# Eight-core diffusion block: convolution mean and norm spread over the far steps, sums of a far block behind the near tiles, modulation chunks in the far part, half of the out projection ahead of the state outputs

## Chip, cores and metric

One Trainium2 chip, all 8 cores, one program per core with its own tokens and no exchange between them. The metric is the device time in microseconds of the slowest core, as the median of several executions. The core's engines are TensorE (PE), VectorE (DVE), ScalarE (ACT), GpSimd (POOL) and the DMA queues, of which SyncE (SP) issues nearly all.

## The reference

One layer of a diffusion backbone over 1024 latent and 128 context tokens of 1024 features, float32 throughout:

```python
h = _rmsnorm(x, p['norm1_g'][l]) * (1.0 + sc1) + sh1        # sh, sc, g from silu(cond) @ ada_w + ada_b
z = h @ p['w_in'][l]                                        # 512 ssm, 256 pool, 2 x 256 conv
y_ssm, finals = _ssm_mixer(u_ssm, h0_f, h0_b, p, l)         # bidirectional diagonal complex scan, gelu, GLU
y_pool = _pool_mixer(u_pool, p, l)
y_conv = _conv_mixer(u_conv, p, l)                          # GLU, depthwise width 31, LayerNorm, silu
y = jnp.concatenate([y_ssm, y_pool, y_conv], axis=-1) @ p['w_out'][l]
x = x + g1 * y
h2 = _rmsnorm(x, p['norm2_g'][l]) * (1.0 + sc2) + sh2
f = (jax.nn.silu(h2 @ p['ffn_w1'][l]) * (h2 @ p['ffn_w3'][l])) @ p['ffn_w2'][l]
return x + g2 * f, finals
```

A last RMSNorm follows, and the final states of the context scan are also returned.

## The kernel before

Each core produces 128 latent and 16 context tokens (144 columns, `TOK`). Because the scan runs over all latents in both directions, a core also works out the input projection of the 7 other blocks of 128 latents (the far blocks, `FAR`), only as far as their sum into a state at its own edge.

The program is written out by hand, one instruction stream per engine, joined by semaphores; the order in each stream is the order of its calls. The stages:

*Near part* (to about 105 us). `ada` makes the first third of the modulation from 8 weight chunks. `z_win` and `z_near` are the input projection of the own window and of the own and context tokens; `z_out` on ACT brings each `z_near` tile out and stores it to DRAM, from where `u_in` on SP reads it back in another layout. `far_squares(i)` and `far_mean(i)` sum the squares of far block i for its norm; ACT takes the root (`far_root`). `shift_parts` and `shift_sum` carry the modulation shift through the weights, `w_scale` scales the weights in place, `wb_turn(0..15)` transposes the state's input weights, brought out by `wb_out` on ACT.

*Far part* (to about 239). For each i, TensorE runs `z_far(i)` (8 matmuls of 128 x 512 over k), `weigh(i)` (tokens by powers of lambda), and `gather` and `gather_turn` on what VectorE made. VectorE runs `far_values(i)` (tile `u`, the normed projection), `products(i)`, `far_step(i)`, `positions(i)` (position added to block i, two ahead), and in between the `taps` of the depthwise convolution (31 taps on 2 tiles, line 1375), `output_weights`, and the own `scan`. `far_in(i)` on SP loads block i into one of two buffers once `z_far(i - 2)` is done. The convolution's LayerNorm takes its mean (`conv_mean`) ahead of far step 2 and its variance (`conv_var`) in it. `lag_kernels` makes a Toeplitz kernel that goes to DRAM (`kb_dram`) and is read back by 16 DMAs of 128 KB (`toeplitz` on SP, lines 343 to 351) into `toep`; `bblk`, one of its operands, is made on GpSimd.

*Tail* (239 to 284). `outputs_of_inputs(m)` (by `toep`) and `outputs_of_states(m)` make the scan's output in PSUM, ACT applies gelu, VectorE transposes; then the GLU product (L866), the out projection (`out_half`, L852: 4 of the 8 k-tiles of an output tile, k 4 to 7 being pool and convolution, k 0 to 3 the scan's part), the residual `x1` on VectorE (L1582), `xg` on GpSimd and the sum of squares (L875).

*FFN* (284 to the end). `up_raw`, `up` and `down` over 22 tiles of 128 hidden columns.

Weights come as 67 chunks of 1 MB (`chunk(i)`) into a ring of 8 slots. `SLOT` says which chunk goes where; slots 4 to 7 lie over `lam`, which `weigh` reads until the last far block. SP issues chunks in the order written and waits for each slot's last use. In the modulation's second part (`AT_ADA2`, 16 chunks) only slots 0 and 1 are used in turn, 2 and 3 holding the input projection's weights until the last `z_far`. Chunks `AT_GLU` (1) and `AT_OUT` (4) follow, then the 33 of the FFN.

```python
SLOT = [i % FRING for i in range(N_ADA1)] + [0, 1, 0, 2, 3] + [(1 + i) % 2 for i in range(N_ADA2)] + [2, 3, 1, 0, 2]
        def far_in(i):
            if i >= 2:
                sp.wait_ge(sem("zf_done"), i - 1)
        far_in(2)
        ada2 = AT_ADA2
        chunks(ada2 + 2, ada2 + 3)
```

`ada(i)` on TensorE waits for its chunk and frees its slot; the order of its calls around `z_far(0)` is `ada(ada2)`, `ada(ada2 + 1)`, `wb_turn` 2 to 5, `z_far(0)`, `wb_turn` 6 to 15, `z_far(1)`, `weigh(0)`, `pool_linear`, `chunk_states` 0 to 7, mean of the convolution, `ada(ada2 + 2)`, `ada(ada2 + 3)`.

## Time and profile before

| | us |
|---|---|
| Median of 3 runs (lowest, highest) | 422.31 (421.61, 424.19) |
| Profiled execution | 425.01 |
| Its span, core 0, the slowest | 423.4 |
| Spans of the 8 cores | 409.4 to 423.4 |
| PE, DVE, ACT, POOL busy on core 0 | 357.5, 227.2, 106.1, 37.1 |

The profile is one execution on the slowest core. A group line names the source line, engine and operation, output and inputs, and count. A float32 matmul call stands as two MATMUL records, so `x16` is 8 calls (a transpose stands as one). In a timeline each row is a start, a duration to the last end, and in brackets the idle time before it with what ended it. PEclk is the TensorE clock that was granted, 1.00 being 2.4 GHz.

### The profile page before, as it was taken

To read this page: it belongs to the slowest core of one execution; us is meant where nothing else is said; L and a number is where in the kernel's file an instruction comes from. 1 tells how busy PE (TensorE), PEld (TensorE's weight loads), DVE (VectorE), ACT (ScalarE), POOL (GpSimd) and SP (SyncE) were. 2 spreads that over 40 slices of the span, in tenths; PEclk is the share of its full clock that TensorE was granted. 3 is DMA by queue.
4 is the path that set the end of the run, shared out by engine and by line. 5 is a ranking of instruction groups with operands and counts; after the bars stand their busy time and mean duration, and the time that the engine had idled before them with its cause. 6 is when DMAs were issued, how large, how long until landed. Compare 5 with 4: busy or idle time off the path is not lost.

```text
span 423.4 us, 8750 instructions; the slowest of 8 cores (409.4 to 423.4 us)
## 1 busy us (share of the span) xinstructions
PE 357.5 (84%) x3330; PEld 277.2 (65%) x3330; DVE 227.2 (54%) x492; ACT 106.1 (25%) x241; POOL 37.1 (9%) x52
## 2 busy tenths in 40 slices
PE   0285899867999999989968289589999999999993
PEld 0120798753658444535434259589999999999993
DVE  2869999999699989996776722103200000000014
ACT  3230734338325202242050323102100000000024
POOL 0300067040000000000001001312000000000000
PEclk9995699969999999989999779969999999999997
DMA  7999993411170654516999939987777777774001
GB/s 187 322 330 329 322 328 133 117 23 37 42 258 4 215 188 154 193 48 250 113 244 160 317 113 306 311 302 255 256 272 293 254 262 284 255 260 184 0 2 57
DMA packets 24217, 84.48 MB, mean 200 GB/s; under 512 B 7280, under 2 KB 13424, under 8 KB 15472
## 3 DMA queue, kind: packets, MB, share of 16 engines
q1 hardware_dynamic: 23024, 82.91, 63.0%
q10 hardware_dynamic: 1152, 1.02, 0.7%
q8 instruction: 27, 0.44, 0.4%
q14 instruction: 14, 0.11, 0.1%
HBM read 82.28 MB, written 1.64 MB: 198 GB/s over the span
## 4 chain that ended last, share of the span: by engine, by line
PE 52%; DVE 28%; DMA 9%; issue 7%; ACT 3%; DVEq 1%; POOL 1%; SPq 0%; ACTq 0%; POOLq 0%
PE banks L915 17%; PE banks L926 9%; PE banks L619 5%; DMA ring<-in_weights 4%; PE banks L902 4%; DMA xW<-in_x 3%; DVE pS L1295 2%; DVE prod L1399 2%; PE banks L852 2%; PE banks L502 2%; DVE ptmp L1294 2%; DVE pS L1294 2%; PE banks L640 2%; PE banks L733 2%; PE banks L521 1%
## 5 line engine op out<-in xcount | busy, mean ns | idle before, releaser
L915 PE MATMUL banks<-h,ring 128*128 128x144 f32 x576 | 72.0, 286 | 0.0
L915 PEld LDWEIGHTS banks<-h,ring 128*128 128x128 f32 x576 | 71.2, 190 | 0.0
L1615 DVE TENSOR_TENSOR fT<-gs,banks 128x144 f32<-128x144 f32 x18 | 5.5, 304 | 99.5 <-ACT gs L1217 99.5
L619 PE MATMUL banks<-ring,xf 128*128 128x512 f32 x112 | 49.6, 596 | 0.0
L926 PE MATMUL banks<-fT,ring 128*128 128x144 f32 x320 | 40.8, 286 | 0.0
L926 PEld LDWEIGHTS banks<-fT,ring 128*128 128x128 f32 x320 | 39.9, 190 | 0.0
L619 PEld LDWEIGHTS banks<-ring,xf 128*128 128x128 f32 x112 | 20.7, 190 | 23.4 <-issue 23.4
L502 PE MATMUL banks<-ring,condT 128*2 128x512 f32 x192 | 26.9, 679 | 4.7 <-DMA ring<-in_weights 4.7
L1217 ACT ACTIVATE gs<-banks 128x144 f32<-128x144 f32 x18 | 5.3, 292 | 99.9 <-PE banks L915 99.9
L521 PE MATMUL banks<-sq,ones_d 128*128 128x336 f32 x16 | 7.4, 615 | 18.7 <-ACT sq L1085 18.4
L577 PE MATMUL banks<-xW,ring 128*128 128x208 f32 x96 | 19.9, 365 | 0.0
L640 PE MATMUL banks<-lam,u 128*32 128x256 f32 x320 | 19.8, 398 | 0.0
L1375 DVE SCALAR_TENSOR_TENSOR cacc<-va,pv,cacc 128x176 f32<-128x176 f32 x60 | 19.1, 394 | 0.0
L577 PEld LDWEIGHTS banks<-xW,ring 128*128 128x128 f32 x96 | 17.8, 205 | 1.1 <-issue 1.0
L1399 DVE TENSOR_TENSOR prod<-banks,brow 128x1024 f32<-128x1024 f32 x14 | 16.5, 1219 | 3.0 <-PE banks L640 1.5
L521 PEld LDWEIGHTS banks<-sq,ones_d 128*128 128x128 f32 x16 | 3.5, 253 | 22.1 <-issue 22.1
L502 PEld LDWEIGHTS banks<-ring,condT 128*2 128x2 f32 x192 | 4.3, 87 | 19.9 <-issue 19.4
L589 PE MATMUL banks<-xW,ring 128*128 128x256 f32 x64 | 17.2, 430 | 0.0
L852 PE MATMUL banks<-ymp,ring 128*128 128x144 f32 x64 | 10.6, 318 | 6.9 <-DMA ring<-in_weights 6.7
L902 PE MATMUL banks<-xg,ring 128*128 128x146 f32 x128 | 16.3, 287 | 0.0
L902 PEld LDWEIGHTS banks<-xg,ring 128*128 128x128 f32 x128 | 16.1, 189 | 0.0
L589 PEld LDWEIGHTS banks<-xW,ring 128*128 128x128 f32 x64 | 13.7, 218 | 2.8 <-issue 0.6
(246 smaller groups left out, 531.6 us busy)
## 6 DMA issues: line engine op xcount, KB each, us to landing
ring<-in_weights SPq DMA_DIRECT2D x67, 1024.0 KB, 7.9
xf<-in_x SPq DMA_DIRECT2D x7, 512.0 KB, 3.8
toep<-kb_dram SPq DMA_DIRECT2D x16, 128.0 KB, 10.4
brow<-in_rows SPq DMA_DIRECT2D x3, 512.0 KB, 26.8
xW<-in_x SPq DMA_DIRECT2D x1, 1344.0 KB, 12.3
kc<-in_consts SPq DMA_DIRECT2D x1, 818.0 KB, 7.3
out_tokens<-res SPq DMA_DIRECT2D x2, 288.0 KB, 2.3
...
```

The costliest lines, as they stand in the source:

```text
L502: last = mm(B[7][32 * q:32 * q + 2, :], condT[:, k, :], ring[SLOT[i]][:, 512 * q:512 * q + 512], start=(k == 0), stop=(k == KT - 1))
L577: last = mm(B[t][:, 0:WIN], w_tile(i, 8 * (t % 2) + k), xW[:, k, 0:WIN], start=(k == 0), stop=(k == KT - 1))
L589: last = mm(B[m % 2][:, 0:2 * P], w_tile(i, 8 * (m % 2) + k), view(xW, k * NEAR + C_OWN, [[WIN - C_OWN, 2], [1, P]]), start=(k == 0), stop ...
L619: last = mm(B[i % 2][:, :], xf[i % 2][:, k, :], w_rows(k), start=(k == 0), stop=(k == KT - 1))
L640: last = mm(bv(2, 256 * pg, [[1, 256]], 32 * j, 32), uf[i % 2][t_][:, 32 * q:32 * q + 32], lam[:, t_, q, :, :], start=(t_ == 0), stop=(t_ ...
L852: last = mm(B[O_BANK[m % 4]][:, 0:TOK], w_tile(i, 8 * (m % 2) + k), rhs, start=(k == 4), stop=(k == 3))
L902: last = mm(B[f][:, RAW * e:RAW * e + RAW], w_tile(i, KT * e + k), xg[:, k, :], start=(k == 0), stop=(k == KT - 1))
L915: last = mm(B[f % 4][:, TOK * e:TOK * e + TOK], w_tile(i, KT * e + k), h2[:, k, :], start=(k == 0), stop=(k == KT - 1))
L926: last = mm(B[4 + m // 3][:, TOK * (m % 3):TOK * (m % 3) + TOK], w_tile(i, KT * e + m), fT[f % 4][:, :], start=(f == 0 and m % 3 == 0), st ...
L1294: step(TT(view(ptmp, 0, [[NPAIR * n, 2], [n, NPAIR], [1, n]]), by(1), src(True), ALU.mult), TT(dst, by(0), src(False), ALU.mult))
L1375: tapped = STT(cacc[j][:, :], src, w, cacc[j][:, :], ALU.mult, ALU.add)
L1399: TT(view(prod[r], 0, [[256, 4], [P, 2], [1, P]]), bv(2, 0, [[256, 4], [P, 2], [1, P]]), view(brow[g % 2], r * 4 * P, [[P, 4], [0, 2], [1, ...
```

## The change

On TensorE, `z_near(3)` and `shift_parts` come ahead of `far_squares(1)`, and `ada(ada2)` ahead of `shift_sum`; PSUM banks are dealt anew (`W_BANK`, `G_BANK`, `O_BANK`; `shift_sum` goes to bank 4). On ACT a Sqrt table is loaded ahead of the first far squares. The 16 chunks of the modulation's second part are used earlier: two behind `z_far(0)`, two ahead of and two behind `chunk_states`, and two in each far step 2 to 5, none behind; SP issues them in that order. Its rows (`mod_row`, `mod_turn`, `modulation`) move with them into the far part. The convolution's taps split 4, 10, 17 around `far_values(0)`, `far_values(1)` and `products(0)`; its mean is taken in far step 2, its variance in 3, the scaling in 4. `bblk` is cleared by GpSimd at the start and filled by ACT in far step 3. The 16 Toeplitz loads are issued by GpSimd. `AT_GLU` and three out chunks are issued at the last `z_far`, the fourth (now in slot 4) and FFN chunks at the last `weigh`. The k 4 to 7 halves of output tiles 0 to 2 go ahead of `outputs_of_states`, into one PSUM bank, the others behind the states and behind the GLU; `x1` of the first three tiles waits for all three.

```diff
-SLOT = [i % FRING for i in range(N_ADA1)] + [0, 1, 0, 2, 3] + [(1 + i) % 2 for i in range(N_ADA2)] + [2, 3, 1, 0, 2]
-SLOT += [4, 5, 6, 7, 3, 1, 0, 2] * (-(-(NCHUNK - AT_FFN) // FRING))
+SLOT = [i % FRING for i in range(N_ADA1)] + [0, 1, 0, 2, 3] + [(1 + i) % 2 for i in range(N_ADA2)] + [2, 3, 1, 0, 4]
+SLOT += [5, 6, 7, 2, 3, 1, 0, 4] * (-(-(NCHUNK - AT_FFN) // FRING))
...
-            if SLOT[i] >= RING and AT_FFN <= i < AT_FFN + FRING:
+            if i >= AT_GLU and SLOT[i] >= RING and SLOT[i] not in SLOT[AT_GLU:i]:
...
-        def toeplitz(lo, hi):
...
-        chunks(ada2 + 2, ada2 + 3)
-        for i in range(3, FAR):
+        chunks(ada2 + 2, ada2 + 3, ada2 + 4, ada2 + 5)
+        far_in(3)
+        chunks(ada2 + 6, ada2 + 7, ada2 + 8, ada2 + 9)
+        for i in range(4, FAR):
             far_in(i)
...
                 rows_in(2)
-            chunks(ada2 + 2 * i - 2, ada2 + 2 * i - 1)
-        toeplitz(0, CH // 2)
-        chunks(ada2 + 12, ada2 + 13)
-        toeplitz(CH // 2, CH)
-        sp.wait_ge(sem("zf_done"), FAR)
+            chunks(ada2 + 2 * i + 2, ada2 + 2 * i + 3)
+        chunks(AT_GLU, AT_OUT, AT_OUT + 1, AT_OUT + 2)
         for c0, n, o in ((C_OWN, OWN, 0), (C_OCTX, OCTX, OWN)):
             sp.dma_start(view(xres, o, [[TOK, KT], [1, n]]), dview(A["x"], c0, [[KT * NTOK, P], [NEAR, KT], [1, n]])).then_inc(sem("xres_in"), 16)
-        chunks(ada2 + 14, ada2 + 15, AT_GLU, AT_OUT)
+        chunks(AT_OUT + 3, AT_FFN, AT_FFN + 1, AT_FFN + 2)
         sp.wait_ge(sem("finals"), 2)
         sp.dma_start(O["states"], fins[:, :, :]).then_inc(sem("outputs"), 16)
-        chunks(AT_OUT + 1, AT_OUT + 2, *range(AT_FFN, AT_FFN + FRING - RING), AT_OUT + 3, *range(AT_FFN + FRING - RING, NCHUNK))
+        chunks(*range(AT_FFN + 3, NCHUNK))
...
+        nc.gpsimd.memset(bblk[:, :, :, :], 0.0).then_inc(sem("bblk"), 1)
...
-        pool.wait_ge(sem("bb_made"), 2)
-        step(nc.gpsimd.memset(bblk[:, :, :, :], 0.0))
-        for par in range(2):
-            nc.gpsimd.tensor_copy(view(bblk, 16 * par, [[32, 2 * Q], [1, HD]], 64 * par, 64),
-                                  view(bb, 0, [[HD, 2 * Q], [1, HD]], 64 * par, 64)).then_inc(sem("bblk"), 1)
-            pool.wait_ge(sem("bblk"), par + 1)
+        pool.wait_ge(sem("kb_out"), 64)
+        pool.wait_ge(sem("taps"), 2)
+        for s in range(CH):
+            for par in range(2):
+                nc.gpsimd.dma_start(view(toep, par * P, [[2 * P, NPAIR], [1, P]], 16 * s, 16),
+                                    dview(kb_dram, par * 16 * rk + (CH - 1 - s) * HD, [[rk, 16], [32 * rk, NPAIR], [1, P]])).then_inc(sem("toep_in"), 16)
...
         far_mean(0)
+        z_near(3)
+        shift_parts()
         far_squares(1)
-        z_near(3)
+        ada(ada2)
+        shift_sum()
+        wb_turn(0)
+        wb_turn(1)
         far_mean(1)
-        shift_parts()
-        wb_turn(0)
-        shift_sum()
-        wb_turn(1)
-        ada(ada2)
         ada(ada2 + 1)
...
         z_far(0)
+        ada(ada2 + 2)
+        ada(ada2 + 3)
         for c in range(6, 16):
...
         pool_linear()
+        ada(ada2 + 4)
+        ada(ada2 + 5)
         for c in range(8):
             chunk_states(c)
-        pe.wait_ge(sem("taps"), 2)
-        pe.wait_ge(sem("v_evac"), 8)
-        channel_mean(cacc, "conv_mean")
         far_squares(2)
-        ada(ada2 + 2)
-        ada(ada2 + 3)
+        ada(ada2 + 6)
+        ada(ada2 + 7)
         for i in range(2, FAR):
...
             if i == 2:
+                pe.wait_ge(sem("taps"), 2)
+                pe.wait_ge(sem("v_evac"), 8)
+                channel_mean(cacc, "conv_mean")
+            if i == 3:
                 pe.wait_ge(sem("dev_sq"), 2)
...
             if i + 1 < FAR:
-                ada(ada2 + 2 * i)
-                ada(ada2 + 2 * i + 1)
+                ada(ada2 + 2 * i + 4)
+                ada(ada2 + 2 * i + 5)
+        mod_turn(2, 4)
         gather(FAR - 2)
...
         weigh(FAR - 1)
-        ada(ada2 + 12)
-        ada(ada2 + 13)
         pe.wait_ge(sem("toep_in"), 256)
         outputs_of_inputs(0)
-        pe.wait_ge(sem("mod"), 2)
+        pe.wait_ge(sem("mod"), 3)
         outputs_of_inputs(2)
...
         gather_turn(FAR - 1)
-        outputs_of_states(0)
-        outputs_of_states(1)
-        outputs_of_states(2)
-        ada(ada2 + 14)
-        ada(ada2 + 15)
-        pe.wait_ge(sem("y_rows"), 2)
-        outputs_of_inputs(3)
-        mod_turn(2, 6)
-        outputs_of_states(3)
...
         pe.wait_ge(sem("mixed"), 4)
+        pe.wait_ge(sem("ada_row"), 3)
+        for m in range(3):
+            out_half(m, range(4, KT))
+        outputs_of_states(0)
+        outputs_of_states(1)
+        outputs_of_states(2)
+        pe.wait_ge(sem("y_rows"), 2)
+        outputs_of_inputs(3)
+        outputs_of_states(3)
         pe.wait_ge(sem("y_rows"), 6)
-        for m in range(2):
-            out_half(m, range(4, KT))
...
-        for m in range(2, 4):
+        pe.wait_ge(sem("y_rows"), 8)
+        for m in range(4, 6):
...
         for m in range(KT):
+            if m >= 6:
+                out_half(m, range(4, KT))
+            out_half(m, range(4)).then_inc(sem("o_done"), 1)
             if m >= 4:
-                pe.wait_ge(sem("x1_made"), 2 * (m - 3))
-                out_half(m, range(4, KT))
-            if m >= 2:
-                sum_squares(1, m - 2)
-            out_half(m, range(4)).then_inc(sem("o_done"), 1)
-        sum_squares(1, KT - 2)
+                sum_squares(1, m - 4)
+        for m in range(KT - 4, KT - 1):
+            sum_squares(1, m)
...
         def up_raw(f):
...
             pe.wait_ge(*arrived(i))
+            pe.wait_ge(sem("x1_made"), 2 * (5 + f))
...
+        table_for(ACT.Sqrt)
         far_squares(0)
...
         far_squares(1)
+        z_out(2)
         far_root(0)
-        z_out(2)
-        keep_sums(1)
         z_out(3)
-        far_root(1)
         act.wait_ge(sem("bb_made"), 2)
...
         A_(bpart[:, :], B[4][:, :], ACT.Copy, scale=32.0).then_inc(sem("bpart"), 1)
+        keep_sums(1)
         for k in range(4):
             w_scale(k)
+        far_root(1)
         act.wait_ge(sem("shift_sum"), 1)
         for k in range(4, KT):
...
+            if i == 3:
+                for j in range(2):
+                    act.wait_ge(sem("dev"), j + 1)
+                    A_(lnq[j][:, :], cacc[j][:, :], ACT.Square).then_inc(sem("dev_sq"), 1)
                 act.wait_ge(sem("conv_var"), 1)
                 A_(lnr[:, :], B[4][:, 0:CW], ACT.Sqrt, scale=D / 256, bias=eps[:, 0:1]).then_inc(sem("ln_root"), 1)
+            if i == 2:
+                mod_row(1)
+            if i == 3:
+                act.wait_ge(sem("bblk"), 1)
+                for par in range(2):
+                    A_(view(bblk, 16 * par, [[32, 2 * Q], [1, HD]], 64 * par, 64),
+                       view(bb, 0, [[HD, 2 * Q], [1, HD]], 64 * par, 64), ACT.Copy).then_inc(sem("bblk"), 1)
+            if i == 6:
+                mod_row(2)
             if i == 4:
-                mod_row(1)
...
-        state_weights(0)
         window(4, va[:, 1, :])
         positions(1)
+        state_weights(0)
         state_weights(1)
...
         state_weights(3)
-        taps(0, 6)
+        taps(0, 4)
         far_values(0)
-        taps(6, 14)
         positions(2)
-        taps(14, 24)
+        taps(4, 14)
         far_values(1)
-        taps(24, TAPS)
         dve.wait_ge(sem("zn_done"), 4)
...
         products(0)
+        taps(14, 24)
+        positions(3)
+        taps(24, TAPS)
         dve.wait_ge(sem("gated"), 2)
...
         output_weights(0)
-        positions(3)
-        dve.wait_ge(sem("conv_mean"), 1)
-        for j in range(2):
-            STT(cacc[j][:, :], B[4][:, 0:CW], -D / 256, cacc[j][:, :], ALU.mult, ALU.add).then_inc(sem("dev"), 1)
         output_weights(1)
...
             far_values(i)
+            if i == 6:
+                modulation(1, 4)
             if i < 5:
...
             products(i - 1)
-            if i == 2:
+            if i == 4:
                 dve.wait_ge(sem("ln_root"), 1)
...
                 positions(i + 2)
+            if i == 2:
+                dve.wait_ge(sem("conv_mean"), 1)
+                for j in range(2):
+                    STT(cacc[j][:, :], B[4][:, 0:CW], -D / 256, cacc[j][:, :], ALU.mult, ALU.add).then_inc(sem("dev"), 1)
             if i < 5:
...
                 far_step(i - 2)
-                modulation(1, 4)
                 scan(12, BL)
...
         far_step(FAR - 2)
+        modulation(2, 4)
         products(FAR - 1)
         far_step(FAR - 1)
...
-            if m == 2:
-                modulation(2, 6)
...
         for m in range(4):
...
         for m in range(KT):
-            dve.wait_ge(sem("o_done"), m + 1)
+            dve.wait_ge(sem("o_done"), max(m + 1, 3))
             for o, n, who in both:
-                STT(x1[:, m, o:o + n], B[O_BANK[m % 4]][:, o:o + n], modc[:, 2 * KT + m, who:who + 1], xres[:, m, o:o + n], ALU.mult, ALU.add).then_inc(sem("x1_made"), 1)
+                c0 = o + (TOK * m if m < 3 else 0)
+                STT(x1[:, m, o:o + n], B[O_BANK[m]][:, c0:c0 + n], modc[:, 2 * KT + m, who:who + 1], xres[:, m, o:o + n], ALU.mult, ALU.add).then_inc(sem("x1_made"), 1)
...
```

## Rows read from the trace of the kernel before

**Rows 1.** Cores: span from first to last instruction and mean granted clock.

```profile
core 0: 423.4 us, clock 0.938
```

**Rows 2.** Timeline of PE, core 0, in the tail: start, duration, instructions.

```profile
238.67 2.82 PE L733 MATMUL banks<-wc,stf 64*32 64x128 f32 x95 [5.66 <-DVE stf L1558]
...
244.93 2.93 PE L733 MATMUL banks<-wc,stf 64*32 64x128 f32 x97 [3.44 <-issue]
...
276.89 2.26 PE L852 MATMUL banks<-ymp,ring 128*128 128x144 f32 x8 [6.70 <-DMA ring<-in_weights]
...
284.20 2.23 PE L902 MATMUL banks<-xg,ring 128*128 128x146 f32 x16
```

**Rows 3.** Windows, core 0: length, busy PE, PEld, DVE, ACT, POOL, PEclk, DMA share, GB/s.

```profile
88.00:94.00 6.00, 5.83 (x27) 4.48 (x28) 5.65 (x5) 0.81 (x3) 1.93 (x2) 0.50 0.08 26
...
148.00:195.00 47.00, 43.97 (x488) 21.24 (x486) 40.94 (x69) 10.07 (x24) 0.00 (x0) 0.96 0.47 164
```

**Rows 4.** Timeline of DVE, core 0, in the far part.

```profile
119.97 6.38 DVE L1375 SCALAR_TENSOR_TENSOR cacc<-va,pv,cacc 128x176 f32<-128x176 f32 x20
...
126.59 0.75 DVE L1389 SCALAR_TENSOR_TENSOR u<-banks,rt,zshift 128x512 f32<-128x512 f32 x1 [0.17 <-DVE rt L1381]
...
148.38 0.75 DVE L1389 SCALAR_TENSOR_TENSOR u<-banks,rt,zshift 128x512 f32<-128x512 f32 x1 [0.25 <-DVE rt L1381]
...
194.56 0.75 DVE L1389 SCALAR_TENSOR_TENSOR u<-banks,rt,zshift 128x512 f32<-128x512 f32 x1 [2.06 <-PE banks L619]
```

**Rows 5.** Timeline of PE, core 1, in the tail.

```profile
236.44 4.36 PE L733 MATMUL banks<-wc,stf 64*32 64x128 f32 x192 [5.66 <-DVE stf L1558]
240.72 1.90 PE L502 MATMUL banks<-ring,condT 128*2 128x512 f32 x16
...
244.21 1.22 PE L733 MATMUL banks<-wc,stf 64*32 64x128 f32 x64
...
265.04 1.22 PE L852 MATMUL banks<-ymp,ring 128*128 128x144 f32 x8 [2.33 <-DMA ring<-in_weights]
...
269.77 2.22 PE L902 MATMUL banks<-xg,ring 128*128 128x146 f32 x16
```

**Rows 6.** Timeline of PE and ACT, core 0, around the first far blocks.

```profile
80.94 3.72 PE L589 MATMUL banks<-xW,ring 128*128 128x256 f32 x16
...
86.47 1.28 ACT L992 ACT_TABLE_LOAD   x1
...
89.19 6.29 PE L589 MATMUL banks<-xW,ring 128*128 128x256 f32 x16
...
105.44 7.03 PE L619 MATMUL banks<-ring,xf 128*128 128x512 f32 x16
112.30 4.54 PE L567 MATMUL banks<-kc,wb 128*128 128x128 f32 x40
```

**Rows 7.** Timeline of DVE and POOL, core 0, state weights and block copies.

```profile
86.59 1.82 POOL L461 COPY bblk<-bb 64x1024 f32<-64x1024 f32 x1
87.44 2.05 DVE L1342 TENSOR_TENSOR wb<-pw,wb_tmp 128x1024 f32<-128x1024 f32 x1
...
95.13 1.22 DVE L1342 TENSOR_TENSOR wb<-pw,wb_tmp 128x1024 f32<-128x1024 f32 x1
```

**Rows 8.** Timeline of the SP queue, core 0.

```profile
112.54 0.35 SPq L331 DMA_DIRECT2D xf<-in_x  x1
112.99 0.85 SPq L320 DMA_DIRECT2D ring<-in_weights  x2
...
200.88 3.76 SPq L350 DMA_DIRECT2D toep<-kb_dram  x8
```

**Rows 9.** Windows, DMA alone: length, PEclk, DMA share, GB/s.

```profile
122.00:123.00 1.00, 1.00 0.64 270
...
222.00:224.00 2.00, 0.50 1.23 115
```

**Rows 10.** Tile toep: time from a DMA's issue to its landing.

```profile
DMA to landing us min/median/max: 3.6/10.4/17.1
```

60 lines of the change are left out of this document (24 added, 36 removed).

## The prediction

> **What bounds the kernel now.** I read the comparison of cores first, then the chain of waits, then each engine's timeline. All cores run the same program, and the slowest, core 0, sets the time [rows 1]. From the first `up_raw` matmul (284.2) to the end it takes 139.2 us [rows 1, 2], TensorE full and weights arriving in time; the edit leaves that alone. So the sum is about when `up_raw` begins. Two stretches lie ahead of it.
>
> The far part (105 to 239) hangs on VectorE: from 148 to 195 it is busy 40.9 of 47 us [rows 3]. Its marks are the values of each far block, u(1) at 126.6, u(2) at 148.4, u(5) at 194.6, where it waited 2.1 for TensorE [rows 4].
>
> The tail runs from `outputs_of_states(0)` to `up_raw`: 238.7 to 284.2, 45.5 us on core 0 [rows 2]. In it lie a 3.4 us gap that nothing in the profile explains and 6.7 us in which the fourth out-projection chunk, queued behind four FFN chunks, had not landed [rows 2]. Core 1 has no such gap, waits 2.3 for the chunk and needs 33.3 us [rows 5].
>
> **The change, part by part.**
>
> *Near tiles.* `z_near(3)` moves ahead of the sums of far block 1. Now it starts at 89.2, behind a root that needs a 1.28 us table load, and takes 6.3 us for what `z_near(2)` does in 3.7, because the granted clock is 0.50 (1.2 of 2.4 GHz) after TensorE's pause [rows 3, 6]. Afterwards the table load stands ahead of the first squares, which puts `z_near(2)` 1.3 us later, to about 82.3; `z_near(3)` follows at 86 and ends near 89.7 instead of 95.5. Behind it the way to `z_far(0)` keeps its length (95.5 to 105.4, 9.9 us) plus about 0.5 for the sums and one modulation chunk put in: `z_far(0)` begins near 100.1 and, at 7.0 [rows 6], ends at 107.2 instead of 112.5. Gain 5.3.
>
> *The copies into `bblk`* go from GpSimd to ScalarE, which in the far steps is busy 10.1 of 47 us [rows 3], so they cost nothing; if that cover were gone it would be two copies, 3.6 us at GpSimd's 1.82 each [rows 7]. Removing them helps VectorE: the same product takes 2.05 beside such a copy and 1.22 without [rows 7]. About 1.5 us, put into taps that then start at 103 instead of 105.
>
> *Modulation chunks in the far part.* Here the change costs. Chunks 2 and 3 of `AT_ADA2` are issued by SP only behind `far_in(2)`, which waits for `z_far(0)` to finish. Now that is 112.5; the block and both chunks (2.5 MB) go out then [rows 8] and the transfers fall off only after 122 [rows 9], 10.4 us later. TensorE has the turns 6 to 15 and `z_far(1)` meanwhile (4.5 and 7 us [rows 6]) and uses the chunks much later. Afterwards `ada(2)` and `ada(3)` stand directly behind `z_far(0)`, the turns and `z_far(1)` behind them. So TensorE stops at 107.2 for 8 us, again briefly, and is through with `ada(3)` at 107.2 + 10.4 + 1.9 = 119.5 (two chunks take 1.90 at the full clock [rows 5], one takes that at half of it). Turns at partly lower clock, 6.5, then `z_far(1)`, 7: it ends at 133.2. u(1) comes at 133.2, not 126.6. VectorE has only the taps to 14 ahead of it and waits some 12 us.
>
> *The taps split.* 34 multiply-adds stand behind u(1) instead of 14. At 6.38 / 20 = 0.32 [rows 4] that is +6.4; the centring of the convolution (0.5) goes out to a later step. Between u(1) and u(2) lay 148.4 - 126.6 = 21.8, then 27.7. u(2) at 160.9: 12.5 late.
>
> *Norm spread, and what is given back.* Total VectorE work of the far steps is unchanged, its waits shrink: the 2.1 at u(5) and some 0.6 of later ones go, since TensorE, also later, is less so (mean and variance of the convolution, 0.4 each, are moved, not added). 12.5 - 2.7 = 9.8. The second modulation row's addition (about 0.4) is in that. States begin at 238.7 + 9.8 = 248.5.
>
> *Toeplitz loads on GpSimd's queue.* No GpSimd DMA is in this trace. Now SP issues them from 200.9 [rows 8]; afterwards they can start about 208.5 and are needed near 239.5, ahead of `gather(6)`: 31 us of room. From below: 2 MB at 115 GB/s with the engines full (share 1.23) [rows 9] is 18 us, hidden. From above: if each must land before the next starts, 16 x 3.6 (shortest landing [rows 10]) = 58 us, 27 over. I take the lower end, as SP's eight went out in 3.8 us [rows 8]. Behind them on GpSimd stands only the position sum on `xres`, wanted by `x1` 16 us after the states begin.
>
> The trace shows GpSimd and VectorE lengthening each other's work [rows 7]. The Trainium skill, SBUF — State Buffer, section "SBUF: two separate sides", says that a DMA issued from GpSimd can starve for descriptors while VectorE is in a two-port mode, and advises the SP or ACT queue. By it the loads would move toward the late end; by the row for the copies, the loss is under 1 us per instruction. It bears on the third rival.
>
> *The tail.* I start from core 1's 33.3 [rows 5]. Its wait for the chunk, 2.3, goes: `AT_GLU` and three out chunks are issued at the last `z_far`, the fourth and FFN chunks when the last `weigh` frees slots 4 to 7. Two modulation chunks go (1.9). The wait for the modulation row and its transposes goes (1.4, up to the 244.2 of the last states). Three pool-and-convolution halves go ahead of the states into an idle wait of 5.66 (3 x 1.0). 33.3 - 2.3 - 1.9 - 1.4 - 3.0 = 24.7. On a core whose states run at core 0's rate (5.75 against 4.36) +1.4, and +1.1 for `up_raw`'s stricter wait on `x1`: 27.2. Against 45.5: -18.3.
>
> **Sum.** 423.4 + 9.8 - 18.3 = 414.9 span. The profiled execution was 425.01, 1.6 outside the span, and 2.7 above the median of 422.31. On the median: 413.8, say 414.
>
> **Rivals.**
> 1. *GpSimd's loads compete.* From the last `z_far` (near 220) four 1 MB chunks and `xres` run beside them. If these go first (18 us at the rates of [rows 9]), the loads' rest, 9 us, ends near 249, 9 past need: 415 to 423. For it: the loads move slowly at full engine share. Against it: 11 us alone first. The Trainium skill, DMA: Bandwidth & Descriptors, section "Queues, rings and completion order", has each engine alternate between queues by packets; by that small packets lose more than half. Chance 0.18.
> 2. *No stop behind `z_far(0)`.* Then u(1) comes near 121.3, u(2) near 149.0; the states begin 2 us sooner than now, 422.3 - 2 - 18.3 = 402. For it: only that VectorE bounds. Against it: SP's order. 0.12.
> 3. *GpSimd issues slowly* (other side). Free up to 31 us for the 16; each microsecond more delays `gather(6)` and everything behind it. At 39.7 us (2.5 each) the gain is used up, at 44 it is over 1% slower, at 58 it is 440. 0.16.
> 4. *The tail keeps part of its loss*, as a gap of 3.4 again and the lower clock: 417 to 422. 0.08.
> The forecast itself, 409 to 418: 0.46.
>
> **How the numbers follow.** One per cent, 4.2 us, is about what a measurement can tell. Faster (under 418.1): 0.44 + 0.06 of rival 1 + 0.12 + 0.02 of rival 4 = 0.64. Same: 0.02 + 0.12 + 0.03 of rival 3 + 0.06 = 0.23. Slower: 0.13. The range, 402 to 424, leaves out most of rival 3 and the lower third of rival 2.
>
> **What would show it.** `ada(2)` waiting about 8 us for its chunk behind `z_far(0)`, with clock 0.50 after it; u(1) near 133, u(2) near 161; states near 248; no wait for a chunk between there and `up_raw`, and about 27 us of it. Wrong would be: `z_far(1)` ending before 125 (rival 2), or TensorE waiting for `toep` ahead of `gather(6)` (rivals 1 and 3).

## The result and the profile after

The changed kernel takes 425.52 us (median of 20 runs; 423.0 the lowest), the kernel before beside it 422.92 (20 runs; 419.9 the lowest). The ratio is 1.0072, 95% interval 1.0049 to 1.0096: slightly slower, within the one per cent that I called "same", and 11.7 us above the 413.8 of my sum. In some executions of either kernel some cores run at a lower granted clock; below, whole spans are compared only for cores whose mean clock is 0.93 or more, and marks ahead of the FFN are read on the half of the chip, or the cores, that ran without it (the undisturbed cores).

The cores, in the profiled execution (the columns as in [rows 1]):

```profile
core 0: 417.8 us, clock 0.946
core 1: 423.0 us, clock 0.933
core 2: 424.0 us, clock 0.937
...
core 6: 419.8 us, clock 0.943
```

Before, the eight cores lay between 409.4 and 423.4, mean 415.4. Now they lie between 417.8 and 424.0, mean 420.8. The mean core lost 5.4 us, the slowest 0.6: before, one core was far worse in the tail than the rest, and the change took its trouble away while it slowed all of them.

Where it went, as starts in us, mean over the eight cores, read from each core's timelines:

| | before | after | difference |
|---|---|---|---|
| `z_far(0)` | 104.0 | 98.7 | -5.3 |
| u(1) | 124.8 | 131.8 | +7.0 |
| u(2) | 146.6 | 159.9 | +13.3 |
| u(6) | 209.4 | 221.7 | +12.3 |
| products(6) | 226.1 | 238.8 | +12.7 |
| `outputs_of_states(0)` | 236.5 | 251.6 | +15.1 |
| `up_raw` | 276.1 | 282.1 | +6.0 |

TensorE of core 2, now the slowest, around the first far blocks (answers to [rows 6]; timeline, columns as there):

```profile
99.41 7.03 PE L609 MATMUL banks<-ring,xf 128*128 128x512 f32 x16
115.85 1.89 PE L493 MATMUL banks<-ring,condT 128*2 128x512 f32 x8 [9.41 <-DMA ring<-in_weights]
118.53 1.89 PE L493 MATMUL banks<-ring,condT 128*2 128x512 f32 x8 [0.79 <-DMA ring<-in_weights]
120.35 6.55 PE L558 MATMUL banks<-kc,wb 128*128 128x128 f32 x40
126.74 7.03 PE L609 MATMUL banks<-ring,xf 128*128 128x512 f32 x16
```

`z_far(0)` comes earlier, then TensorE stops 9.4 us for `ada(2)` and 0.8 for `ada(3)`, at a granted clock of 0.50 behind the stop (115.8 to 120.3); the turns and `z_far(1)` stand behind. SP's queue shows why, answering to [rows 8]: block and chunks go out when `z_far(0)` is through, at 106.5.

```profile
106.52 0.35 SPq L331 DMA_DIRECT2D xf<-in_x  x1
106.97 13.89 SPq L320 DMA_DIRECT2D ring<-in_weights  x4
```

VectorE of core 2, answering to [rows 4], waits 14.6 us for u(1) and then has 34 multiply-adds to do before u(2):

```profile
133.87 0.75 DVE L1390 SCALAR_TENSOR_TENSOR u<-banks,rt,zshift 128x512 f32<-128x512 f32 x1 [14.64 <-PE banks L609]
139.27 6.35 DVE L1376 SCALAR_TENSOR_TENSOR cacc<-va,pv,cacc 128x176 f32<-128x176 f32 x20
...
146.74 4.46 DVE L1376 SCALAR_TENSOR_TENSOR cacc<-va,pv,cacc 128x176 f32<-128x176 f32 x14
...
162.31 0.75 DVE L1390 SCALAR_TENSOR_TENSOR u<-banks,rt,zshift 128x512 f32<-128x512 f32 x1 [0.94 <-PE banks L609]
```

Ahead of the states a further 3 us are lost on core 2, in two parts. The first, 1.7 us, is on every core: GpSimd's two sums on `xres` run at 250.35, since `xres` has only just landed, and VectorE's instructions on `dt` beside them take 1.27 and 1.63 us for what takes 0.42 and 0.76 without. Before, on core 0, the same sums ran from 231.43 to 233.70, while VectorE was waiting anyway.

```profile
250.35 1.10 POOL L459 TENSOR_TENSOR xres<-xres,kc 128x512 f32<-128x512 f32 x1 [28.67 <-DMA xres<-in_x]
251.41 1.44 POOL L461 TENSOR_TENSOR xres<-xres,kc 128x512 f32<-128x512 f32 x1
```

```profile
250.13 0.42 DVE L1558 TENSOR_TENSOR dt<-edge,step 128x256 f32<-128x256 f32 x1
250.46 1.27 DVE L1559 TENSOR_TENSOR dt<-edge,step 128x256 f32<-128x256 f32 x1
251.84 1.63 DVE L1561 TENSOR_TENSOR dt<-dt,dt 128x256 f32<-128x256 f32 x2
```

The second part, 1.2 us, is on cores 1, 2 and 5 alone. There TensorE's granted clock is 0.50 over the last gather (244.0 to 247.0 on core 2, behind 4 us in which TensorE was busy for 0.9), and VectorE waits 3.4 to 3.6 us for `Fe`, which is made from that gather, where the five other cores, at 1.00, wait 2.3. Core 2, then core 0:

```profile
247.80 0.23 DVE L1411 TENSOR_TENSOR F<-F,Fe 128x64 f32<-128x64 f32 x1 [3.52 <-ACT Fe L998]
```

```profile
243.07 0.23 DVE L1411 TENSOR_TENSOR F<-F,Fe 128x64 f32<-128x64 f32 x1 [2.31 <-ACT Fe L998]
```

From products(6) to the states these three cores take 13.5 us and the other five 12.2 to 12.4, against 10.4 or 10.5 on all eight before.

The tail of core 2, answering to [rows 2, 5]:

```profile
254.58 4.13 PE L723 MATMUL banks<-wc,stf 64*32 64x128 f32 x174 [4.40 <-DVE stf L1564]
262.20 1.01 PE L723 MATMUL banks<-wc,stf 64*32 64x128 f32 x18 [3.49 <-issue]
...
267.95 4.08 PE L860 MATMUL banks<-yT,ring 128*128 128x144 f32 x32
...
285.35 2.16 PE L895 MATMUL banks<-xg,ring 128*128 128x146 f32 x16
```

From the states to `up_raw` it is 30.8 us, with no wait for a ring chunk. But the unexplained gap, before on two of eight cores (3.44 on core 0 [rows 2], 1.51 on core 6), is now on all eight, 2.8 to 4.5 us, and behind the same 174th record of the states on every one. A second gap of the same name, 1.3 to 2.3 us, stands in the chunk states on all eight cores, behind their 236th record (core 2: 2.06 us ahead of 148.04); before, no core has one over 0.7 us there. On core 2 it costs little, since VectorE waits only 0.94 us for `z_far(2)` behind it. The loads through GpSimd's queue cost nothing: sixteen issues in 9.06 us, and no wait for `toep`.

```profile
212.62 9.06 POOL L453 DMA_DIRECT2D toep<-kb_dram  x16 [132.72 <-DMA kb_dram<-kbp]
```

### The profile page after: what moved, and what is told of

Its sections match the earlier page's. It is cut to its first block, busy times and chain, and to the rows that moved or that the text cites. A ratio compares the mean times of both kernels' runs of the same rounds, so it can differ in the third digit from the quotient of the medians.

```text
span 424.0 us, 8745 instructions; the slowest of 8 cores (417.8 to 424.0 us)
## 1 busy us (share of the span) xinstructions
PE 357.3 (84%) x3330; PEld 277.0 (65%) x3330; DVE 227.1 (54%) x492; ACT 108.5 (26%) x244; POOL 43.0 (10%) x66
## 2 busy tenths in 40 slices
DMA packets 20632, 84.47 MB, mean 199 GB/s; under 512 B 7280, under 2 KB 9328, under 8 KB 11888
## 4 chain that ended last, share of the span: by engine, by line
PE 77%; DVE 8%; DMA 5%; issue 4%; ACT 3%; POOL 1%; DVEq 0%; SPq 0%; ACTq 0%; POOLq 0%
PE banks L908 17%; PE banks L609 11%; PE banks L919 9%; PE banks L568 4%; PE banks L895 4%; PE banks L493 4%; PE banks L630 3%; PE banks L580 3%; PE banks L838 3%; DMA xW<-in_x 3%; DMA ring<-in_weights 3%; PE banks L700 2%; PE banks L558 2%; PE banks L545 2%; PE banks L723 2%
## 5 line engine op out<-in xcount | busy, mean ns | idle before, releaser
L493 PE MATMUL banks<-ring,condT 128*2 128x512 f32 x192 | 28.5, 705 | 15.9 <-DMA ring<-in_weights 15.9
L453 POOL DMA_DIRECT2D toep<-kb_dram x16 | 9.1, 575 | 132.7 <-DMA kb_dram<-kbp 132.7
L568 PEld LDWEIGHTS banks<-xW,ring 128*128 128x128 f32 x96 | 17.6, 203 | 1.0 <-issue 1.0
L630 PEld LDWEIGHTS banks<-lam,u 128*32 128x32 f32 x320 | 10.0, 115 | 8.4 <-issue 3.1
L1390 DVE SCALAR_TENSOR_TENSOR u<-banks,rt,zshift 128x512 f32<-128x512 f32 x7 | 5.3, 751 | 17.6 <-PE banks L609 16.7
## 6 DMA issues: line engine op xcount, KB each, us to landing
brow<-in_rows SPq DMA_DIRECT2D x3, 512.0 KB, 24.3
xW<-in_x SPq DMA_DIRECT2D x1, 1344.0 KB, 12.3
```

The lines of the kernel that those rows point to most:

```text
L493: last = mm(B[7][32 * q:32 * q + 2, :], condT[:, k, :], ring[SLOT[i]][:, 512 * q:512 * q + 512], start=(k == 0), stop=(k == KT - 1))
L568: last = mm(B[t][:, 0:WIN], w_tile(i, 8 * (t % 2) + k), xW[:, k, 0:WIN], start=(k == 0), stop=(k == KT - 1))
L630: last = mm(bv(2, 256 * pg, [[1, 256]], 32 * j, 32), uf[i % 2][t_][:, 32 * q:32 * q + 32], lam[:, t_, q, :, :], start=(t_ == 0), stop=(t_ ...
```

## The experiments

Theory: three causes. (a) The modulation chunks behind `z_far(0)` stop TensorE, and VectorE then bounds what follows. (b) GpSimd's sums slow VectorE ahead of the states. (c) The gap in the states comes from the burst of four chunks that goes out there. Rivals: the taps behind u(1) are what matters; VectorE's slow instructions are hidden; the gap has nothing to do with the transfers; GpSimd's queue costs or earns something.

**The changed kernel again.** 

> The changed kernel as it is, as the measure for the three beside it on this chip. Expected as before: 0.7% above the kernel before, about 425.5 us; u(2) near 162 on the slower cores, outputs_of_states(0) 12 to 13.5 us behind products(6), a gap of about 3 us inside the states on every core.

Its cores at a clock of 0.93 or more (14 core spans): median 420.9, from 415.8 to 424.6, against 417.8 to 424.0 in the first profile; the gap 3.4 and 4.7 us on cores 0 and 1. This is the measure for the spans below. The next four experiments ran on another chip, without the changed kernel beside them, so their spans say less than their marks. For the kernel before, 21 such spans on that chip have median 418.1, and 10 on a third 415.6.

**Chunks 2 and 3 behind `z_far(1)`.**

```diff
         z_far(0)
-        ada(ada2 + 2)
-        ada(ada2 + 3)
...
         z_far(1)
+        ada(ada2 + 2)
+        ada(ada2 + 3)
         weigh(0)
```

> Only TensorE's order is changed: the chunks ada(2) and ada(3), which stood directly behind z_far(0), stand behind z_far(1). Theory (the stop for those chunks, 9.4 + 0.8 us on core 2, is what makes the far part late, and VectorE bounds it from u(1) on): z_far(1) follows the turns without a stop, u(1) comes near 120 instead of 133.9, u(2) near 148.5 instead of 162.3, products(6) near 228 instead of 241, and the whole takes about 412 us, 13 less than the changed kernel. Rival (the lateness comes from the taps put behind u(1), or the far part then waits for later chunks): u(1) early, but u(2) near 155 to 160 and the time 419 to 425.

u(1) came at 115.8 to 120.8 on the four cores of the undisturbed half, as the theory says. But u(2) came at 149.5 to 153.0. `outputs_of_states(0)` began at 242.1 to 245.1 instead of 249.7 to 254.6, and spans have median 415.7 (17, from 412.5), 2.4 us less than the kernel before on this chip. The theory's u(2) was missed by 1 to 4.5 us and its 412 by some 5; the rival's ranges were not reached. Core 6 shows what took the rest, between u(1) at 120.1 and u(2) at 153.0:

```profile
126.10 1.89 PE L493 MATMUL banks<-ring,condT 128*2 128x512 f32 x8 [3.75 <-DMA ring<-in_weights]
129.56 1.89 PE L493 MATMUL banks<-ring,condT 128*2 128x512 f32 x8 [1.57 <-DMA ring<-in_weights]
131.37 11.06 PE L700 MATMUL banks<-u,wb 128*64 128x32 f32 x256
```

```profile
142.54 0.76 DVE L1359 TENSOR_TENSOR wc_tmp<-pws,cc 128x576 f32<-128x576 f32 x1 [2.78 <-PE banks L700]
...
153.04 0.75 DVE L1390 SCALAR_TENSOR_TENSOR u<-banks,rt,zshift 128x512 f32<-128x512 f32 x1 [2.80 <-PE banks L609]
```

The next pair, 4 and 5, is requested only when 2 and 3 are used, and stopped TensorE ahead of the chunk states; VectorE waited 2.8 for those and 2.8 for `z_far(2)`. A chunk moved one place hands its stop to the next pair.

**Ten more taps ahead of u(1).**

```diff
-        taps(4, 14)
+        taps(4, 24)
         far_values(1)
...
-        taps(14, 24)
         positions(3)
```

> Ten more taps (14 to 23, 20 multiply-adds, 6.4 us) stand ahead of u(1), into the 14.6 us in which VectorE waits for TensorE, as in the kernel before. Theory (my step: 34 instead of 14 multiply-adds behind u(1) cost 6.4 us there): u(1) stays near 133.9, u(2) comes near 156 instead of 162.3 and the time is about 419. Rival (TensorE, not VectorE, bounds the stretch between u(1) and u(2), or the gain is given back later): u(2) near 160 and 423 to 425 us.

Mixed, and mostly the rival. On core 6, u(1) at 133.3 and u(2) at 161.8: the 6.4 us came back as waits of 2.2 us for the chunk states and 5.2 for `z_far(2)`. On four of the eight cores u(2) came 24.3 to 25.2 behind u(1), on the other four 27.9 to 28.4; the changed kernel has 27.7 to 28.7. Spans: median 421.9 (17). So the taps as such cost 3 to 4 us on half of the cores and nothing on the others; TensorE, stopped earlier, is right behind VectorE here. A part of TensorE's lateness is the gap in the chunk states, 2.1 us on core 6.

**GpSimd's sums later.**

```diff
         pool.wait_ge(sem("xres_in"), 32)
+        pool.wait_ge(sem("entered"), 4)
```

> GpSimd's two position sums on xres wait until VectorE has entered all states. Theory (they collide with VectorE's last products ahead of the states, 1.27 and 1.63 us for what takes 0.42 and 0.76): from products(6) to outputs_of_states(0) 11.5 instead of 13.5 us, time about 423.5, 2 us less than the changed kernel. Rival (TensorE or ScalarE ends last there, and VectorE's slow products are hidden): the stretch stays at 13.5 and the time at 425.5.

From products(6) to the states the undisturbed cores took 10.5, 10.7, 11.2 and 11.8 us, where these cores of the changed kernel took 12.2 to 13.5, and VectorE's instructions are at their short lengths again. On core 6:

```profile
247.02 0.42 DVE L1560 TENSOR_TENSOR dt<-edge,step 128x256 f32<-128x256 f32 x1
247.54 0.76 DVE L1562 TENSOR_TENSOR dt<-dt,dt 128x256 f32<-128x256 f32 x2
```

Cause (b) stands. Over all eight cores, those with TensorE at a full clock over the last gather go from 12.2 to 12.4 us to 10.5 to 10.7, so the sums are worth 1.7 us. Cores 2, 6 and 7, whose clock is again 0.50 over all or most of it, keep 11.8, 11.8 and 11.2, which is the other part; no run here takes that part away by itself. The spans do not show the gain: median 421.6 (18), on a chip whose FFN was longer (from `up_raw` to the end 140 to 143.5 us on the undisturbed cores of the four kernels run there, 139 elsewhere; over the FFN of the kernel with chunks 2 and 3 moved, core 6 has a granted clock of 0.95, the changed kernel 0.99).

**The burst later.**

```diff
+        sp.wait_ge(sem("y_done"), 3)
         chunks(AT_OUT + 3, AT_FFN, AT_FFN + 1, AT_FFN + 2)
```

> The fourth out-projection chunk and the first three FFN chunks (4 MB), which go out when the last weigh has run, wait until three of the four groups of outputs are done (y_done 3). Theory (the gap of 2.8 to 4.5 us inside the states that nothing releases is TensorE's instruction stream coming late behind full DMA rings): the gap shrinks under 1 us on every core and the time is about 422, 3 us less, unless up_raw then waits for its first chunk. Rival (the gap has nothing to do with these transfers): it stays at 3 to 4 us and the time at 425.5 or more.

The gap is 0, 0.8, 1.1 and 0 on the undisturbed cores (0.4 at most on the others), and the tail 25.8, 28.0, 28.5 and 25.8 us. No wait for a chunk at `up_raw` took its place. Core 4:

```profile
249.68 4.67 PE L724 MATMUL banks<-wc,stf 64*32 64x128 f32 x192 [4.40 <-DVE stf L1565]
254.28 0.65 PE L712 MATMUL banks<-toep,u 128*32 128x128 f32 x16
```

The trace also shows what ends the gap. The DMA queue `q8 instruction` carries packets of 16 KB, and one of them lands inside it. On core 2 of the changed kernel it goes out at 259.8 and is through at 260.75, and TensorE goes on at 262.20. Packets by queue (queue and kind: packets, MB, share of 16 engines) over that gap, 258.7 to 262.2:

```profile
q1 hardware_dynamic: 275, 1.32, 92.0%
q8 instruction: 1, 0.02, 1.7%
```

On all eight cores the gap in the states ends 1.3 to 1.6 us after this packet has landed, and in all traces of this case together, 194 gaps named "issue" of over 0.7 us, it is 1.1 to 1.6 us each time. In the changed kernel the packet goes out 4.7 to 6.3 us behind the start of the states, with the engines at a share of 0.95 to 1.03 over their first 5 us. With the burst held it goes out after 1.5 to 2.3 us, at a share of 0.01 to 0.03. On core 4 it is the only packet from 249.7 to 254.3:

```profile
q8 instruction: 1, 0.02, 1.3%
```

The median span is 420.1 (29), less of a gain than in the tail, on the same chip with the long FFN.

**Eighty small matmuls ahead of the states.**

```diff
+        pe.wait_ge(sem("e_sides"), 2 * FAR)
+        rows = kc[:, K_ROWS:K_ROWS + 32]
+        for _ in range(80):
+            mm(bv(6, 0, [[1, 32]], 0, 32), rows, rows, start=True, stop=True)
         outputs_of_states(0)
```

> The changed kernel with 80 small matmuls put into TensorE's wait ahead of outputs_of_states(0); they write a bank that is overwritten later, so the result is the same. Theory (TensorE's next block of instructions comes late behind the full rings): the gap sits at a place in the stream, so it moves 80 matmuls ahead, from behind the 174th matmul of the states to behind about the 94th, on every core, and ends no earlier than the block lands, so it may grow. Rival (it is bound to a moment, such as a collision with the transfers or with another engine's work): it stays at 261 to 262, about 8 us behind the start of the states, or behind the 174th again.

The trace records each of these matmuls twice, so the stream is shifted by 160 records, not 80. The gap moved by 158, from behind the 174th record of the states to behind the 16th, on all eight cores (the expected 94th counted each matmul once). Core 0:

```profile
247.45 5.25 PE L849 MATMUL banks<-kc 128*32 128x32 f32 x160
252.63 0.48 PE L723 MATMUL banks<-wc,stf 64*32 64x128 f32 x16
255.90 3.32 PE L723 MATMUL banks<-wc,stf 64*32 64x128 f32 x126 [2.78 <-issue]
262.26 1.92 PE L723 MATMUL banks<-wc,stf 64*32 64x128 f32 x50 [3.04 <-issue]
```

On seven of the eight a second one follows 126 records on. So the gap is bound to a place in TensorE's instruction stream and not to a moment, and the run with the burst held shows that it needs the burst: only that was changed there, and the instruction packet went out about 3 us sooner. Over the stretch with the gap of the changed kernel, 254 to 262 on core 2, the DMA share is 0.99 (359 GB/s). The trace has no row for when a packet was asked for, so where it waits, in the rings or ahead of them, stays open.

**The kernel before with the chunk's slot alone.**

```diff
-SLOT = [i % FRING for i in range(N_ADA1)] + [0, 1, 0, 2, 3] + [(1 + i) % 2 for i in range(N_ADA2)] + [2, 3, 1, 0, 2]
-SLOT += [4, 5, 6, 7, 3, 1, 0, 2] * (-(-(NCHUNK - AT_FFN) // FRING))
+SLOT = [i % FRING for i in range(N_ADA1)] + [0, 1, 0, 2, 3] + [(1 + i) % 2 for i in range(N_ADA2)] + [2, 3, 1, 0, 4]
+SLOT += [5, 6, 7, 2, 3, 1, 0, 4] * (-(-(NCHUNK - AT_FFN) // FRING))
...
-            if SLOT[i] >= RING and AT_FFN <= i < AT_FFN + FRING:
+            if i >= AT_GLU and SLOT[i] >= RING and SLOT[i] not in SLOT[AT_GLU:i]:
...
-        chunks(AT_OUT + 1, AT_OUT + 2, *range(AT_FFN, AT_FFN + FRING - RING), AT_OUT + 3, *range(AT_FFN + FRING - RING, NCHUNK))
+        chunks(AT_OUT + 1, AT_OUT + 2, AT_OUT + 3, *range(AT_FFN, NCHUNK))
```

> The kernel before with one part of the change alone: the fourth out-projection chunk has slot 4 and goes out ahead of the first FFN chunks, instead of waiting for slot 2 behind four of them. Theory (my step: the wait of 2.3 to 6.9 us for that chunk in the tail goes): no wait for a ring chunk between the states and up_raw, time 4 to 6 us less than the kernel before, about 417.5. Rival (the stream of chunks is then behind elsewhere: up_raw waits for its first chunk, or the states get the gap): 421 to 423 us.

Ratio to the kernel before 0.9897, 95% interval 0.9814 to 0.998: 428.3 to 428.7 us on a chip where the kernel before takes 431.9 to 436.0 (the cores at 0.89 in both). That is about 1%, 0.8 to 8 us by the interval, so the theory's 4 to 6 us are in it but not measured closely. No wait for a ring chunk in the tail on any core, and no gap, though the DMA share is 0.41 to 0.96 over the first 5 us of the states. This part of the change is a gain by itself. The missing gap fits the instruction packets: here one came 1.7 to 4.2 us ahead of the states, as on the six cores of the kernel before without a gap (1.5 to 3.8 us ahead), where on its cores 0 and 6 it came 3.8 and 2.0 us into them.

**Toeplitz loads on SP's queue.** The block of sixteen loads moves from GpSimd to SP, with its waits:

```diff
-                nc.gpsimd.dma_start(view(toep, par * P, [[2 * P, NPAIR], [1, P]], 16 * s, 16),
...
+                sp.dma_start(view(toep, par * P, [[2 * P, NPAIR], [1, P]], 16 * s, 16),
...
         chunks(AT_GLU, AT_OUT, AT_OUT + 1, AT_OUT + 2)
```

> The changed kernel with the sixteen toeplitz loads on SP's queue, right ahead of the gated-linear and out-projection chunks, instead of on GpSimd's. Theory (GpSimd's queue moved them in 768 packets and 9.06 us of issue; through SP they were 4096 packets of 512 B, some 20 us of full rings at about 110 GB/s): SP's chunks and xres come 5 to 10 us later, no wait on toep, or one of under 3 us ahead of gather(6), and the time is within 2 us of the changed kernel. Rival (GpSimd's queue was worth much): TensorE waits over 5 us for toep or for an out-projection chunk and the time is over 1% above the changed kernel.

Same time: median span 420.4 (26), no wait for `toep`. From issue to landing 9.6 us instead of 9.2 (medians, core 2; 9.6 to 10.2 and 9.0 to 9.6 over the eight cores). The packets differ (24216 in all instead of 20632), the time not.

**Every pair one place later.** 2 and 3 behind `z_far(1)`, 4 and 5 behind the chunk states, then a pair at the end of each far step, 14 and 15 in the last (`mod_row(1)` moves to step 3, `mod_turn(2, 4)` behind `gather_turn(FAR - 2)`).

```diff
-        chunks(ada2 + 2, ada2 + 3, ada2 + 4, ada2 + 5)
+        chunks(ada2 + 2, ada2 + 3)
         far_in(3)
-        chunks(ada2 + 6, ada2 + 7, ada2 + 8, ada2 + 9)
+        chunks(ada2 + 4, ada2 + 5, ada2 + 6, ada2 + 7)
...
-            chunks(ada2 + 2 * i + 2, ada2 + 2 * i + 3)
+            chunks(ada2 + 2 * i, ada2 + 2 * i + 1)
+        chunks(ada2 + 14, ada2 + 15)
...
-            if i + 1 < FAR:
-                ada(ada2 + 2 * i + 4)
-                ada(ada2 + 2 * i + 5)
+            ada(ada2 + 2 * i + 2)
+            ada(ada2 + 2 * i + 3)
```

> Every pair of modulation chunks from the second on stands one place later in TensorE's order: 2 and 3 behind z_far(1), 4 and 5 behind the chunk states, then one pair in each far step up to 14 and 15 in the last. With only 2 and 3 moved, u(1) came at 116 to 121, but 4 and 5 then stopped TensorE for 5 us ahead of the chunk states, and VectorE waited 2.8 for those and 2.8 for z_far(2). Theory: both stops go, u(2) comes near 148, products(6) near 227 (the changed kernel: 236 to 241), outputs_of_states(0) near 239.5, and the time is about 412 us. Rival (the far part then waits for something else, such as the last pair or the out-projection chunk behind it): products(6) near 232 and 418 us or more.

u(2) came at 144 to 149 on the undisturbed cores, as hoped, and u(6) at 206 to 211. Then both theory and rival: products(6) at 225 to 235, and the states only at 243 to 249. The last pair and the toeplitz loads ran into each other. Core 3:

```profile
214.89 1.49 PE L494 MATMUL banks<-ring,condT 128*2 128x512 f32 x8 [2.67 <-DMA ring<-in_weights]
...
230.98 1.94 PE L712 MATMUL banks<-toep,u 128*32 128x128 f32 x32 [6.20 <-DMA toep<-kb_dram]
```

A toeplitz load takes 14.3 us to land there (median, up to 27.7) instead of 9.2. Five of the six undisturbed cores wait 3.5 to 6.2 us for `toep`. This is the wait of my rival 1, with one pair of modulation chunks more beside the loads than it had. Spans: median 414.8 (26).

**The same with sums and burst held**, by the two edits shown above.

> The same, with GpSimd's position sums held until VectorE has entered the states and the burst of four chunks held until three groups of outputs are done. Theory (the three causes add: 12 us of lateness, 1.6 for the sums, 3 to 5 for the gap): 4 to 6 us less than with the chunks moved alone, about 407 us, with no gap over 1 us in the states. Rival: the FFN then starts with too few chunks landed, up_raw waits for a chunk, and it is not faster than the chunks moved alone.

Median 409.8 (24), 5 us less, and no gap over 0.25 in the states on the undisturbed cores; the tail is 24.5 to 25.4 us. The theory's 407 was missed by 3, its step of 4 to 6 us was met. So (b) and (c) together add to (a).

**Pairs ahead of the toeplitz loads.** Chunks 2 to 5 as in the kernel with every pair moved, 6 and 7 behind `z_far(2)`, from 8 on as in the changed kernel.

```diff
         for i in range(4, FAR):
             far_in(i)
+            if i == 4:
+                chunks(ada2 + 8, ada2 + 9)
...
             z_far(i)
+            if i == 2:
+                ada(ada2 + 6)
+                ada(ada2 + 7)
```

> Chunks 2 and 3 stand behind z_far(1), 4 and 5 behind the chunk states, 6 and 7 behind z_far(2), and from 8 on every pair stands where the changed kernel has it, the last in the far step before the last. With every pair one place later the last one met the toeplitz loads: TensorE waited 2.7 to 6 us for its chunk and up to 6.2 for toep. Theory: those waits go and the lead stays, u(2) near 148, products(6) 225 to 226, outputs_of_states(0) near 238, up_raw near 269 and a span near 408 us on a core whose mean clock is about 0.95 (the changed kernel there: 418 to 424). Rival (some other wait takes the lead back): products(6) at 230 or later and a span of 413 us or more.

No wait for `toep`, but u(3) 18 to 22 us behind u(2): chunks 8 and 9, wanted at the end of far step 2, came late and `z_far(3)` stood behind them. Products(6) at 227 to 234, median span 412.2 (26) instead of the theory's 408: mostly the rival.

**The same with sums and burst held**, in two runs.

> The same, with GpSimd's position sums held until VectorE has entered the states, and the burst of four chunks held until three groups of outputs are done. Theory (three causes that add): outputs_of_states(0) near 236, no gap over 1 us in the states, 25 us from there to up_raw, and a span of 400 to 403 us on a core at a mean clock of 0.95. Rival (the held burst is late for the FFN): up_raw or a later step waits for its chunk and the span is not below that of the kernel with the pairs moved alone.

> e12_pairs_sums_burst again, beside the last version on one chip: spans of 400 to 409 us on cores at a mean clock of 0.95, products(6) 226 to 232, and a time about 3% under the kernel before where the cores of both run at the same clock.

Median 404.6 (20), above the theory's 400 to 403, and 405.6 (22), within the 400 to 409 expected of the second run. The sums and the burst are worth 6.6 and 7.6 us here, against 5 above. Chunks 8 and 9 are still late (u(3) 16 to 21 us behind u(2)), and gaps of up to 1.1 us remain in the states on some of the undisturbed cores.

**A pair right behind `z_far(2)`, `z_far(3)`, `z_far(4)`**, then one at the end of steps 4 and 5, sums and burst held as well; SP issues the chunks in the order of their use.

```diff
             z_far(i)
+            if i < 5:
+                ada(ada2 + 2 * i + 2)
+                ada(ada2 + 2 * i + 3)
...
-            if i + 1 < FAR:
+            if i in (4, 5):
                 ada(ada2 + 2 * i + 4)
```

> As the last combination (sums and burst held), with a pair of modulation chunks right behind each of z_far(2), z_far(3) and z_far(4), then one at the end of the fourth and one at the end of the fifth far step. In the last combination chunks 8 and 9 came too late for the end of far step 2, where z_far(3) stood behind them: u(3) came 18 to 19 us after u(2) instead of 14.5. Theory: no wait of over 2 us for a ring chunk before z_far(6), u(3) 14.5 us after u(2), u(6) near 206, products(6) near 223, outputs_of_states(0) near 233.5, up_raw near 258.5, and spans of 396 to 400 us on cores at a mean clock of 0.95 (400.6 to 408.7 in the last combination). Against the kernel before 4 to 5% faster where the cores of both run at the same clock. Rival (the last pairs meet the toeplitz loads, as with every pair moved): products(6) over 18 us behind u(6), or a wait for toep, and spans of 402 us or more.

u(3) came 14.3 behind u(2), but u(5) 27.1 behind u(4) on core 2:

```profile
188.57 1.89 PE L496 MATMUL banks<-ring,condT 128*2 128x512 f32 x8 [10.19 <-DMA ring<-in_weights]
```

```profile
182.40 0.33 SPq L337 DMA_DIRECT2D brow<-in_rows  x1
182.82 36.72 SPq L320 DMA_DIRECT2D ring<-in_weights  x8
```

`rows_in(2)` waits on SP's queue for products(3), and chunks 12 and 13 stood behind it. Median 414.1 (32). A miss through my own order.

**That order mended.**

```diff
-            if i == 6:
-                rows_in(2)
             chunks(ada2 + 2 * i, ada2 + 2 * i + 1)
+            if i == 6:
+                rows_in(2)
```

> As e13_pairs_behind_zfar, with SP's request for the third group of rows, which waits for products(3), behind that for chunks 12 and 13 instead of ahead of it. There the request stood at 182.4 with chunks 12 and 13 behind it, and TensorE waited 10.2 us for them ahead of z_far(5). Theory: that wait goes, u(5) comes 15.5 us behind u(4) instead of 27, products(6) near 223, outputs_of_states(0) near 234, up_raw near 259, spans of 396 to 400 us on cores at a mean clock of 0.95. Rival (the last pair then meets the toeplitz loads): a wait of over 3 us ahead of z_far(6) or for toep, and spans of 402 us or more.

Waits for a ring chunk in the far part come to 1.1 us at most. Core 1:

```profile
234.17 2.23 PE L726 MATMUL banks<-wc,stf 64*32 64x128 f32 x128 [2.67 <-DVE stf L1568]
...
258.91 2.16 PE L899 MATMUL banks<-xg,ring 128*128 128x146 f32 x16
```

On the four undisturbed cores products(6) comes at 223.2 to 226.9, the states at 233.8 to 237.8 and `up_raw` at 258.8 to 262.8. The marks are the theory's; the spans, with median 402.1 (26, from 397.0 to 405.7), lie mostly above its 396 to 400. The kernel before has 414.9 on the same chip (6 spans, from 406.4 to 420.5). Two executions in which all cores ran at 0.95 or more took 407.0 and 407.3 us; the kernel before took 422.9 in the runs beside the changed one, on another chip. That is 3 to 4% less than before by these two measures. A ratio of whole runs at one clock on one chip was not had.

## Why the prediction was wrong

The path through the far part up to u(2) was right. What failed is the rest: the lateness that was to be given back (2.7 us, 1.0 measured), the step from products(6) to the states, which was put at no loss, and the size of the tail, which took the gap for an exception. Where the numbers compare core 2 after with core 0 before, each is the slowest core of its kernel.

**Near tiles: right.** -5.3 forecast, -5.3 measured (mean); `z_far(0)` at 99.4 on core 2 for 100.1. `z_near(3)` runs from 85.65 in 3.70 us at a clock of 1.00, where a start at 86 and an end at 89.7 were forecast.

**The stop behind `z_far(0)`: right**, and so rival 2 is false. 8 us and a short one forecast, 9.4 and 0.8 measured; u(1) forecast at 133.2 (its own terms add up to 133.0), at 133.9 on core 2. Moving the two calls took the stop away.

**u(2): right** in size, 160.9 forecast, 159.9 in the mean, 162.3 on core 2. The term "34 multiply-adds behind u(1), +6.4" was less solid than it looked: giving 20 of them back won 3 to 4 us on four of the eight cores and nothing on the others, as TensorE's chain through the chunk states and `z_far(2)` was nearly as late.

**"What is given back", 2.7 us: wrong.** From u(2) to products(6) the mean lateness went from 13.3 to 12.7, and on core 2 from 13.9 to 12.9. The wait of 2.1 at u(5) did go: the scaling of the convolution, 1.9 us, filled its place and left far step 2, which became 1.2 shorter. But VectorE's two later waits for TensorE, 0.90 and 0.59 us before, were still 0.96 and 0.67, where 0.6 of them was to go, and the centring, 0.5 us taken off ahead of u(2), was not added to the step that it went to.

**The step to the states: wrong by 3.** I let the lateness pass through unchanged. On core 2, from products(6) to the states, it is 13.5 us instead of 10.4. Of these 3 us, 1.7 are the position sums on `xres`, which moved beside VectorE's last instructions ahead of the states, and 1.2 are the last gather at half the granted clock. What made the clock fall on just three cores stays open. My sentence that these sums are "wanted by `x1` 16 us after the states begin" looked at who waits for them, not at who works beside them. The row that priced it stood in my own list: a product of 1.22 us took 2.05 beside a GpSimd copy [rows 7].

**The tail: right in mechanism, wrong in size.** 27.2 forecast, 30.8 on core 2. The wait for the chunk went, as did the two modulation chunks. The difference is the gap of 3.5 us: I took core 1, which has none, as the rule. Without it the tail of core 2 is 27.3 us. With the burst held it is 25.8 to 28.5 us, and 24.5 to 25.4 with the chunks moved as well. Rival 4 had this gap, with 0.08 and alone.

**The base: one core for all.** I set the gain against core 0's 45.5 us, the worst of eight (mean 39.5). An after without gap, compared with a before with gap, booked 3.4 us and core 0's low clock as gain of the change. Mean to mean the tail gained 9.0 us, not 18.3.

In the sum, on core 2 against my figures: states 254.6 for 248.5 (+6.1: u(2) 1.4, what was not given back 1.7, the step to the states 3.0), tail 30.8 for 27.2 (+3.6), the rest 138.6 for 139.2 (-0.6): span 424.0 for 414.9. The last 2.6 us are the correction from one execution to the median, which the after did not need (425.57 profiled, 425.52 median).

**Toeplitz on GpSimd's queue: right**, rival 3 false: 0.57 us per issue, landing in 9.2, over with long before need. The Trainium skill (SBUF — State Buffer, "SBUF: two separate sides") says that a DMA issued from GpSimd waits for its descriptors while VectorE runs in a two-port mode. No such loss shows here: VectorE was busy for 6.8 of the 9.1 us of issuing, none of the sixteen issues took more than 0.75 us, and on SP's queue the time was the same. Which of VectorE's instructions ran in such a mode, if any, the trace does not say. Rival 1, competing loads, was false for the changed kernel. Its wait appeared where every pair was moved and the last one ran beside the loads, and was gone again with a far part as early but that pair ahead of them. (By its own rates the loads' rest there would be 7 us, not 9.)
